# A gather that brings both rows of an expert, and an expert stage that runs by pairs

## The chip, the cores and the metric

The kernel runs on all eight cores of one Trainium2 chip (trn2), two dies of four cores. Each core computes 128 of the 1024 tokens: core i has tokens 128 i to 128 i + 127, with a padded history in front, so that all cores execute the same program and exchange nothing. The metric is the device time of the slowest core in microseconds (us).

## The reference, cut to what matters

The layer is a hybrid block: adaptive layer norm, sparse attention and a gated delta rule side by side, a projection, and then PEER, a mixture over 16384 experts each of which is one row of `u_tab` and one row of `v_tab` (1024 floats, 4 KB, each). The change touches PEER alone. For each token and each of 8 heads:

```
q = (h @ w_query)                                   # 8 heads x 2 halves x 128
s = q . sub_keys                                    # 128 scores per half
s_half, i_half = top_k(s, 16)                       # per half
cand_s, cand_i = top_k(s_half0 + s_half1, 16)       # 16 of 256 sums
expert = i1 * 128 + i2                              # row numbers in the tables
gate = softmax(cand_s)                              # over the 16
act = gelu(u_tab[expert] . h) * gate                # 16 dot products of 1024
y += sum_k act_k * v_tab[expert_k]
out = x + g2 * y
```

So each token needs 8 x 16 = 128 rows of each table, and the rows differ from token to token.

## The kernel before, in words

The work before PEER (norm, projections, attention, delta rule, output projection) takes the first 490 us or so of the span and is not changed. Below, j counts a token's experts from 0 to 127, head h having j = 16 h to 16 h + 15. Tokens lie on the 128 partitions.

**Queries and scores (`search_pe`, L1572; ScalarE in `experts_act`, L1624).** TensorE multiplies by `w_query`, which SP loads as four weight segments, and by the sub-keys, head after head; ScalarE copies each head's scores out of PSUM (L1632, L1635), all eight heads before it does anything else of this stage.

**Search (`experts_dve`, L1653, inner function `search`).** For one head VectorE finds the top 16 of each half, the top 16 sums, and the 16 row numbers (`idx`, L1686), and writes the scores less the maximum (`ce`). It does search(0) and search(1), then for each head h: the 16 dot products u . h2 (L1698, into `dots`), the softmax denominator and gate (L1702 to L1704, after ScalarE's Exp, L1640), act = Gelu(dots) * gate (L1706, after ScalarE's Gelu, L1642), and search(h + 2).

**Gathers (`gather_pool`, L1541).** POOL issues one indirect DMA per expert and table (L1560), each bringing 128 rows of 4 KB, one to a partition: 256 in all, in the order u of head 0, u of head 1, v of head 0, u of head 2, v of head 1, and so on. They go to a ring of 25 slots of 1024 floats a partition: 9 free from the start, 8 after TensorE has done with query segment 1, and 8 after segment 3 (the weights live there until then). A slot is written again when its u row has gone through its dot product (`dot_done`) or its v row through its sum (`y_mm`, `y_own`). POOL issues in order, so that a wait for a slot holds back all gathers behind it.

**Weighted sum (`experts_pe`, L1615).** ScalarE makes, for each expert, the diagonal matrix diag(act_j) from the identity (L1650, four buffers), and TensorE adds diag(act_j) @ v_j to two PSUM banks (L1620); in fp32 that is two matmul calls and four matmul records an expert. ScalarE's order per head is: Exp, Gelu, 16 diagonals. Of the last two heads, every fourth expert (8 in all, `on_dve`, L1531) is instead added by VectorE (L1714, L1717) once all heads' act are done. At the end VectorE adds the residual, half by half (L1726, L1727), and SP stores the result.

The order of all this is written out by hand: each engine runs its own program in order and waits on semaphores.

Of the kernel before, what the change touches and what calls it, by code (L numbers as in the profile page):

```python
# [19 lines left out]
D = 1024  # L20
# [66 lines left out]
def layer(nc, x, valid_in, c_col, w_ada, b_col, b_rows, w_in, q_gain_col, k_gain, w_uv, conv_col, a_log,  # L87
          dt_bias, gdn_gain, w_out, w_query, subT, u_tab, v_tab, out):
    with ExitStack() as ctx:
# [180 lines left out]
        ring += [r.take(D) for _ in range((RT - RX) // D)]  # L270
        EARLY_SLOTS = len(ring)
        r = Region(RW)
        ring += [r.take(D) for _ in range((RX - RW) // D)]
# [1245 lines left out]
        y_own = sem("y_own")  # L1519
# [4 lines left out]
        fetches = [("u", j) for j in range(HEAD_J)]  # L1524
        for h in range(PEER_HEADS):
            if h + 1 < PEER_HEADS:
                fetches += [("u", HEAD_J * (h + 1) + j) for j in range(HEAD_J)]
            fetches += [("v", HEAD_J * h + j) for j in range(HEAD_J)]
        fetch_at = {f: n for n, f in enumerate(fetches)}

        on_dve = [j >= NJ - 2 * HEAD_J and j % 4 == 1 for j in range(NJ)]  # L1531
        on_pe = [j for j in range(NJ) if not on_dve[j]]
        pe_at = {j: n for n, j in enumerate(on_pe)}
        dve_at = {j: n for n, j in enumerate(j for j in range(NJ) if on_dve[j])}

        def row_ready(eng, kind, j):
            n = fetch_at[kind, j]
            eng.wait_ge(row_in[n % RING], 16 * (n // RING + 1))
            return ring[n % RING]

        def gather_pool(pool):  # L1541
            for n, (kind, j) in enumerate(fetches):
                if kind == "u" and j % HEAD_J == 0:
                    pool.wait_ge(idx_done, j // HEAD_J + 1)
                if n == FREE_SLOTS:

                    pool.wait_ge(*released[seg0["query"] + 1])
                if n == EARLY_SLOTS:

                    pool.wait_ge(*released[seg0["query"] + 3])  # L1550
                if n >= RING:
# [8 lines left out]
                pool.indirect_dma_start(  # L1560
                    out=ring[n % RING], out_offset=None, in_=(u_tab if kind == "u" else v_tab)[:, :],
                    in_offset=bass.IndirectOffsetOnAxis(ap=idx[:, j:j + 1], axis=0)).then_inc(row_in[n % RING], 16)
# [52 lines left out]
        def experts_pe(pe):  # L1615
            for n, j in enumerate(on_pe):
                pe.wait_ge(diag_done, n + 1)
                v = row_ready(pe, "v", j)
                for hf in range(2):
                    ins = pe.matmul(bank(hf), diag[n % 4][:, :], v[:, hf * HALF:(hf + 1) * HALF], start=(n == 0),  # L1620
                                    stop=(n == len(on_pe) - 1))
                ins.then_inc(y_mm, 1)

        def experts_act(act):  # L1624
# [12 lines left out]
            for h in range(PEER_HEADS):  # L1637
# [3 lines left out]
                act.wait_ge(dot_done, HEAD_J * (h + 1))  # L1641
                act.activation(gel[:, o], dots[:, o], ACT.Gelu).then_inc(gelu_done, 1)  # L1642
                act.wait_ge(act_ready, h + 1)
                for j in range(HEAD_J * h, HEAD_J * (h + 1)):
                    if on_dve[j]:
                        continue
                    n = pe_at[j]
                    if n >= 4:
# [400 lines left out]
```

## Time and profile before

| | |
|---|---|
| time, median of 3 runs | 962.57 us (962.09 to 963.02) |
| span of the profiled execution (slowest core, 5) | 957.7 us |
| what lies around the span, by the median | 4.9 us |
| spans of the eight cores | 934.9 to 957.7 us |
| TensorE / VectorE / ScalarE / POOL busy | 76% / 60% / 28% / 46% of the span |
| first gather, last gather issued (core 5) | 510.4 us, 937.2 us |
| data moved by DMA in the span | 194.05 MB, mean 203 GB/s |

The profiled execution's own time is not given apart from its span. Times in rows count from the start of the core's span. A share of busy time over the whole span mixes stages; the slices and the windows separate them. The DMA share is the mean busy share of a core's 16 DMA engines. A timeline line gives start, length, engine, source line, operation and, in brackets, how long the engine stood idle before it and what ended this.

### The profile page before, as it was taken

To read this page: it belongs to the slowest core of one execution; us is meant where nothing else is said; L and a number is where in the kernel's file an instruction comes from. 1 tells how busy PE (TensorE), PEld (TensorE's weight loads), DVE (VectorE), ACT (ScalarE), POOL (GpSimd) and SP (SyncE) were. 2 spreads that over 40 slices of the span, in tenths; PEclk is the share of its full clock that TensorE was granted. 3 is DMA by queue.
4 is the path that set the end of the run, shared out by engine and by line. 5 is a ranking of instruction groups with operands and counts; after the bars stand their busy time and mean duration, and the time that the engine had idled before them with its cause. 6 is when DMAs were issued, how large, how long until landed. Compare 5 with 4: busy or idle time off the path is not lost.

```text
span 957.7 us, 9238 instructions; the slowest of 8 cores (934.9 to 957.7 us)
## 1 busy us (share of the span) xinstructions
PE 729.4 (76%) x3120; PEld 462.3 (48%) x3120; DVE 572.5 (60%) x1130; ACT 263.7 (28%) x551; POOL 441.7 (46%) x503
## 2 busy tenths in 40 slices
PE   0689899999898999899996606675875839475667
PEld 0648544455398999886756602232321304132223
DVE  2735759976549998854339583083653829092734
ACT  5412333335434443135330110120212121120221
POOL 6036556620346565410005277456473756557541
PEclk9979999999959999799999757688795968787689
DMA  8944841130422332223186699999999899989993
GB/s 266 308 85 132 260 135 43 38 96 0 106 69 81 98 89 89 88 89 88 45 246 186 206 318 339 334 312 329 316 312 332 280 330 313 334 281 335 327 336 135
DMA packets 71151, 194.05 MB, mean 203 GB/s; under 512 B 10945, under 2 KB 13249, under 8 KB 70977
## 3 DMA queue, kind: packets, MB, share of 16 engines
q0 software_dynamic: 38016, 138.43, 43.9%
q1 hardware_dynamic: 33090, 55.05, 19.2%
q8 instruction: 25, 0.41, 0.2%
q14 instruction: 20, 0.16, 0.1%
HBM read 192.93 MB, written 0.52 MB: 202 GB/s over the span
## 4 chain that ended last, share of the span: by engine, by line
PE 49%; DVE 13%; issue 12%; DMA 11%; POOL 8%; ACT 4%; another core or an unknown queue 3%; SPq 0%; DVEq 0%; ACTq 0%
PE pair L1846 13%; PE pair L1620 12%; POOL arena L1560 8%; DMA arena<-v_tab,idx 6%; PE pair L1135 4%; PE pair L1156 4%; DMA arena<-w_ada 4%; PE pair L1576 3%; PE pair L1450 1%; DVE rows L605 1%; DVE arena L744 1%; DVE top L743 1%; PE pair L1403 1%; DMA arena<-w_in 1%
## 5 line engine op out<-in xcount | busy, mean ns | idle before, releaser
L1620 PE MATMUL pair<-arena,diag 128*128 128x512 f32 x480 | 254.3, 692 | 147.8 <-issue 118.5
L1620 PEld LDWEIGHTS pair<-arena,diag 128*128 128x128 f32 x480 | 103.2, 221 | 298.2 <-issue 289.9
L1560 POOL DMA_INDIRECT arena<-u_tab,idx x128 | 122.0, 953 | 159.0 <-DVE idx L1686 97.1
L1846 PE MATMUL pair<-arena 128*128 128x512 f32 (+3 forms) x560 | 179.1, 480 | 6.1 <-DMA arena<-w_in 4.8
L1560 POOL DMA_INDIRECT arena<-v_tab,idx x128 | 127.0, 992 | 117.0 <-DVE dots L1698 37.0
L1698 DVE CUSTOM_DVE_ANT_0 arena<-arena 128x1024 f32<-128x1024 f32 x128 | 153.7, 1259 | 6.9 <-issue 3.2
L1073 POOL TENSOR_TENSOR arena<-arena,level 128x512 f32<-128x512 f32 x56 | 79.6, 1442 | 122.7 <-PE pair L1135 56.4
L1650 ACT ACTIVATE diag<-ident,act 128x128 f32<-128x128 f32 x120 | 46.0, 399 | 324.7 <-remote 137.9
L1846 PEld LDWEIGHTS pair<-arena 128*128 128x128 f32 x560 | 91.5, 195 | 86.9 <-issue 79.4
L1702 DVE TENSOR_REDUCE gs<-ce 128x1 f32<-128x16 f32 x8 | 1.4, 170 | 177.3 <-ACT ce L1640 94.4
L622 POOL TENSOR_SCALAR arena<-arena,c_sb 128x128 f32<-128x128 f32 x64 | 45.2, 706 | 49.2 <-DMA arena<-w_ada 43.7
L1135 PE MATMUL pair<-arena 128*128 128x64 f32 x384 | 53.0, 294 | 9.4 <-DVE arena L903 5.1
L1135 PEld LDWEIGHTS pair<-arena 128*128 128x128 f32 x384 | 51.2, 212 | 11.7 <-DVE arena L907 5.0
L1156 PE MATMUL pair<-arena 128*128 128x64 f32 x384 | 53.7, 299 | 0.0
L1156 PEld LDWEIGHTS pair<-arena 128*128 128x128 f32 x384 | 51.8, 215 | 0.2
L605 DVE SCALAR_TENSOR_TENSOR rows<-arena,c_sb,rows 128x512 f32<-128x512 f32 x48 | 51.1, 1064 | 0.8
L1790 ACT ACTIVATE arena<-pair 128x512 f32<-128x512 f32 (+3 forms) x32 | 15.9, 499 | 123.7 <-PE pair L1846 123.7
L666 DVE SCALAR_TENSOR_TENSOR arena<-arena,conv_sb 128x1024 f32<-128x1024 f32 (+1 forms) x36 | 37.3, 1036 | 15.9 <-ACT arena L682 14.7
L1576 PE MATMUL pair<-arena 128*128 128x128 f32 x256 | 34.0, 286 | 13.4 <-issue 13.3
L743 DVE MAX8 top<-arena 128x8 f32<-128x1024 f32 x32 | 39.2, 1226 | 0.9
L1576 PEld LDWEIGHTS pair<-arena 128*128 128x128 f32 x256 | 32.2, 203 | 14.7 <-issue 14.7
L744 DVE MATCH_REPLACE8 arena<-top,arena 128x1024 f32<-128x1024 f32 x32 | 38.7, 1208 | 0.0
(271 smaller groups left out, 887.5 us busy)
## 6 DMA issues: line engine op xcount, KB each, us to landing
arena<-w_ada SPq DMA_DIRECT2D x10, 2048.0 KB, 11.3
arena<-w_in SPq DMA_DIRECT2D x6, 2048.0 KB, 10.7
arena<-w_query SPq DMA_DIRECT2D x4, 2048.0 KB, 10.1
arena<-x SPq DMA_DIRECT2D x2, 2048.0 KB, 12.7
arena<-w_ada POOLq DMA_DIRECT2D x8, 512.0 KB, 5.0
arena<-w_out SPq DMA_DIRECT2D x2, 2048.0 KB, 8.5
arena<-u_tab,idx POOLq DMA_INDIRECT x128
arena<-v_tab,idx POOLq DMA_INDIRECT x128
```

Of the source, the lines that this page charges most:

```text
L605: ins = dve.scalar_tensor_tensor(out=row_half(n), in0=w[:, kc, :], scalar=c_sb[:, kc:kc + 1], in1=row_half(n), op0=ALU.mult, op1=ALU.add)
L743: step(dve.max(top8[:, :], score))
L744: step(dve.match_replace(out=score, in_to_replace=top8[:, :], in_values=score, imm_value=TAKEN))
L1073: pool.tensor_tensor(heads(masked), heads(upper[c % 4]), all_heads(level[:, l, :]), ALU.mult).then_inc(d_us, 1)
L1135: ins = pe.matmul(bank(2 * x)[:, h * HALF_P:(h + 1) * HALF_P], masked[:, hcol(h)], even_cols(inv[x][:, hcol(h)], l), start=True, stop=True)
L1156: ins = pe.matmul(bank(2 * x)[:, at:at + HALF_P], invT[(2 * p + x) % 4][:, hcol(h)], n1[x][:, h * HALF_P:(h + 1) * HALF_P], start=True, st ...
L1560: pool.indirect_dma_start(out=ring[n % RING], out_offset=None, in_=(u_tab if kind == "u" else v_tab)[:, :], in_offset=bass.IndirectOffsetO ...
L1576: ins = pe.matmul(q_bank(h, x), w[:, kc, c0:c0 + P], h2T[:, kc, :], start=(kc == 0), stop=(kc == KC - 1))
L1620: ins = pe.matmul(bank(hf), diag[n % 4][:, :], v[:, hf * HALF:(hf + 1) * HALF], start=(n == 0), stop=(n == len(on_pe) - 1))
L1650: act.activation(diag[n % 4][:, :], ident[:, :], ACT.Copy, scale=act16[:, j:j + 1]).then_inc(diag_done, 1)
L1698: dve.tensor_tensor_reduce(out=junk[j % 2], in0=u, in1=h2, scale=1.0, scalar=0.0, op0=ALU.mult, op1=ALU.add, accum_out=dots[:, j:j + 1]).t ...
L1846: ins = pe.matmul(b[:, at:at + wd], stationary(kc), moving(kc), start=(kc == 0), stop=(kc == KC - 1))
```

## The change

The two tables are laid side by side on the host as `uv_tab`, so that a row of 2048 floats (8 KB) holds u and v of one expert. One indirect DMA per expert brings both; the ring has 12 slots of 2048 floats, 4 free at the start, 4 more after query segment 1 and 4 after segment 3. A slot is free again after TensorE's sum of its expert. Gelu, gate product and diagonals follow parts of two experts. VectorE does gate(0) ahead of the first dot product, then for each part: two dot products and the product (`weigh`) of the part before; search(h + 2) stands in the middle of head h, gate(h + 1) at its end. ScalarE does the Exp of head h + 1 at the start of head h, and for each part its Gelu and the diagonals of the part before. TensorE sums all 128 experts.

```diff
-        ring = [r.take(D) for _ in range((RCV - RT) // D)]
-        r = Region(RK)
-        ring += [r.take(D) for _ in range(2)]
+        ring = [r.take(2 * D) for _ in range((RCV - RT) // (2 * D))]
+        ring += [Region(RK).take(2 * D)]
...
         def gather_pool(pool):
-            for n, (kind, j) in enumerate(fetches):
-                if kind == "u" and j % HEAD_J == 0:
+            for j in range(NJ):
+                if j % HEAD_J == 0:
                     pool.wait_ge(idx_done, j // HEAD_J + 1)
-                if n == FREE_SLOTS:
+                if j == FREE_SLOTS:
                     pool.wait_ge(*released[seg0["query"] + 1])
-                if n == EARLY_SLOTS:
+                if j == EARLY_SLOTS:
                     pool.wait_ge(*released[seg0["query"] + 3])
-                if n >= RING:
-                    was, i = fetches[n - RING]
-                    if was == "u":
-                        pool.wait_ge(dot_done, i + 1)
-                    elif on_dve[i]:
-                        pool.wait_ge(y_own, dve_at[i] + 1)
-                    else:
-                        pool.wait_ge(y_mm, pe_at[i] + 1)
+                if j >= RING:
+                    pool.wait_ge(y_mm, j - RING + 1)
                 pool.indirect_dma_start(
-                    out=ring[n % RING], out_offset=None, in_=(u_tab if kind == "u" else v_tab)[:, :],
+                    out=ring[j % RING], out_offset=None, in_=uv_tab[:, :],
...
         def experts_pe(pe):
-            for n, j in enumerate(on_pe):
-                pe.wait_ge(diag_done, n + 1)
-                v = row_ready(pe, "v", j)
+            for j in range(NJ):
+                pe.wait_ge(diag_done, j + 1)
+                uv = row_ready(pe, j)
                 for hf in range(2):
-                    ins = pe.matmul(bank(hf), diag[n % 4][:, :], v[:, hf * HALF:(hf + 1) * HALF], start=(n == 0),
-                                    stop=(n == len(on_pe) - 1))
+                    ins = pe.matmul(bank(hf), diag[j % 4][:, :], uv[:, D + hf * HALF:D + (hf + 1) * HALF],
+                                    start=(j == 0), stop=(j == NJ - 1))
                 ins.then_inc(y_mm, 1)
...
+            def gate_exp(h):
+                o = slice(HEAD_J * h, HEAD_J * (h + 1))
+                act.wait_ge(c_dif, h + 1)
+                act.activation(ce[:, o], ce[:, o], ACT.Exp).then_inc(c_exp, 1)
+            def diagonals(i):
+                act.wait_ge(act_ready, i + 1)
+                for j in parts[i]:
+                    if j >= 4:
+                        act.wait_ge(y_mm, j - 3)
+                    act.activation(diag[j % 4][:, :], ident[:, :], ACT.Copy, scale=act16[:, j:j + 1]
+                                   ).then_inc(diag_done, 1)
+            gate_exp(0)
+            for i, js in enumerate(parts):
+                if i % PARTS_H == 0 and i // PARTS_H + 1 < PEER_HEADS:
+                    gate_exp(i // PARTS_H + 1)
+                o = slice(js[0], js[-1] + 1)
+                act.wait_ge(dot_done, js[-1] + 1)
+                act.activation(gel[:, o], dots[:, o], ACT.Gelu).then_inc(gelu_done, 1)
+                if i:
+                    diagonals(i - 1)
+            diagonals(len(parts) - 1)
...
             search(0)
             search(1)
+            gate(0)
+            for i, js in enumerate(parts):
+                for j in js:
+                    uv = row_ready(dve, j)
+                    if j >= 2:
+                        dve.wait_ge(dot_done, j - 1)
+                    dve.tensor_tensor_reduce(out=junk[j % 2], in0=uv[:, 0:D], in1=h2, scale=1.0, scalar=0.0,
+                                             op0=ALU.mult, op1=ALU.add, accum_out=dots[:, j:j + 1]
+                                             ).then_inc(dot_done, 1)
+                if i:
+                    weigh(i - 1)
+                h, at = divmod(i, PARTS_H)
+                if at == PARTS_H // 2 and h + 2 < PEER_HEADS:
+                    search(h + 2)
+                if at == PARTS_H - 1 and h + 1 < PEER_HEADS:
+                    gate(h + 1)
+            weigh(len(parts) - 1)
             dve.wait_ge(dot_done, NJ)
-            step(dve.tensor_tensor(y_dve, y_dve, rows[:, ROW_G2, :], ALU.mult))
-            step(dve.tensor_tensor(x_own[:, :], x_own[:, :], y_dve, ALU.add))
-            dve.wait_ge(y_mm, len(on_pe))
+            dve.wait_ge(y_mm, NJ)
```

`parts` are the pairs of experts (0, 1), (2, 3), ...; `PARTS_H` is 8. `gate(h)` holds what L1701 to L1704 do, and `weigh(i)` what L1705 and L1706 do, for one part.

## Rows read from the trace of the kernel before

**Rows 1.** The page's slices of the span, 40 equal ones, each 23.9 us.

```profile
PEclk9979999999959999799999757688795968787689
DMA  8944841130422332223186699999999899989993
GB/s 266 308 85 132 260 135 43 38 96 0 106 69 81 98 89 89 88 89 88 45 246 186 206 318 339 334 312 329 316 312 332 280 330 313 334 281 335 327 336 135
```

**Rows 2.** The page's DMA queues: packets, MB, share of 16 engines.

```profile
q0 software_dynamic: 38016, 138.43, 43.9%
```

**Rows 3.** Cores: us from first to last instruction, mean granted TensorE clock.

```profile
core 5: 957.7 us, clock 0.871
...
core 7: 954.4 us, clock 0.859
```

**Rows 4.** Windows of core 0: length, five engines' busy us, clock, DMA share, GB/s.

```profile
700.00:800.00 100.00, 55.88 (x118) 24.31 (x118) 52.77 (x125) 15.80 (x35) 70.90 (x60) 0.76 1.00 325
```

**Rows 5.** Windows of core 5.

```profile
10.00:15.00 5.00, 0.00 (x0) 0.00 (x0) 0.00 (x0) 3.02 (x5) 4.15 (x14) 1.00 1.02 365
20.00:25.00 5.00, 1.09 (x4) 0.72 (x4) 2.91 (x9) 3.60 (x8) 0.00 (x0) 1.00 1.00 327
540.00:550.00 10.00, 9.47 (x84) 9.28 (x84) 3.69 (x8) 1.92 (x5) 0.69 (x1) 1.00 0.17 65
740.00:750.00 10.00, 10.00 (x24) 4.42 (x23) 9.79 (x20) 2.41 (x6) 4.48 (x4) 0.95 0.72 249
850.00:860.00 10.00, 10.00 (x24) 4.41 (x24) 10.00 (x19) 2.38 (x6) 7.32 (x7) 0.99 0.73 235
930.00:935.00 5.00, 5.00 (x13) 2.16 (x12) 4.57 (x5) 1.21 (x3) 4.19 (x4) 1.00 0.62 185
```

**Rows 6.** Windows of core 4.

```profile
10.00:15.00 5.00, 0.00 (x0) 0.00 (x0) 0.00 (x0) 1.04 (x2) 4.15 (x14) 1.00 1.00 350
540.00:550.00 10.00, 0.00 (x0) 0.00 (x0) 8.36 (x30) 4.09 (x8) 7.56 (x9) 0.64 1.01 391
```

**Rows 7.** Timeline of core 5's POOL: start, us, what, idle before and releaser.

```profile
510.42 1.06 POOL L1560 DMA_INDIRECT arena<-u_tab,idx  x1 [97.08 <-DVE idx L1686]
...
530.98 1.01 POOL L1560 DMA_INDIRECT arena<-u_tab,idx  x1 [0.27 <-issue]
549.31 0.93 POOL L1560 DMA_INDIRECT arena<-u_tab,idx  x1 [17.32 <-PE pair L1576]
```

**Rows 8.** Timeline of core 5's ScalarE.

```profile
550.38 0.38 ACT L1635 ACTIVATE arena<-pair 128x256 f32<-128x256 f32 x1 [0.86 <-PE pair L1581]
...
552.08 0.22 ACT L1640 ACTIVATE ce<-ce 128x16 f32<-128x16 f32 x1
...
553.60 0.21 ACT L1642 ACTIVATE gel<-dots 128x16 f32<-128x16 f32 x1
554.13 1.28 ACT L1650 ACTIVATE diag<-ident,act 128x128 f32<-128x128 f32 x4 [0.31 <-DVE act L1706]
```

**Rows 9.** Timeline of core 5's VectorE.

```profile
554.01 0.29 DVE L1659 MAX8 sh<-arena 128x8 f32<-128x128 f32 x1
...
563.44 1.22 DVE L1698 CUSTOM_DVE_ANT_0 arena<-arena 128x1024 f32<-128x1024 f32 x1
...
940.70 1.28 DVE L1714 SCALAR_TENSOR_TENSOR arena<-arena,act 128x1024 f32<-128x1024 f32 x1 [3.21 <-DMA arena<-v_tab,idx]
...
952.46 0.69 DVE L1726 TENSOR_TENSOR arena<-pair,rows 128x512 f32<-128x512 f32 x1 [7.96 <-PE pair L1620]
```

**Rows 10.** Waits on core 5: total us, times, longest.

```profile
ACT diag L1650 <- remote: 137.9, 19, 11.2
```

**Rows 11.** Waits on core 0 from 540 to 960.

```profile
ACT diag L1650 <- PE pair L1620: 315.7, 102, 30.1
```

**Rows 12.** Timeline of core 5's TensorE; an expert is four matmul records.

```profile
599.48 3.78 PE L1620 MATMUL pair<-arena,diag 128*128 128x512 f32 x4 [5.83 <-issue]
...
924.03 28.33 PE L1620 MATMUL pair<-arena,diag 128*128 128x512 f32 x60 [7.26 <-issue]
```

More of the change, by code:

```diff
@@ L87, in layer @@
 def layer(nc, x, valid_in, c_col, w_ada, b_col, b_rows, w_in, q_gain_col, k_gain, w_uv, conv_col, a_log,
-          dt_bias, gdn_gain, w_out, w_query, subT, u_tab, v_tab, out):
+          dt_bias, gdn_gain, w_out, w_query, subT, uv_tab, out):
     with ExitStack() as ctx:
@@ L264, in layer @@
         r = Region(RT)
-        ring = [r.take(D) for _ in range((RCV - RT) // D)]
-        r = Region(RK)
-        ring += [r.take(D) for _ in range(2)]
+        ring = [r.take(2 * D) for _ in range((RCV - RT) // (2 * D))]
+        ring += [Region(RK).take(2 * D)]
         FREE_SLOTS = len(ring)
         r = Region(RX)
-        ring += [r.take(D) for _ in range((RT - RX) // D)]
+        ring += [r.take(2 * D) for _ in range((RT - RX) // (2 * D))]
         EARLY_SLOTS = len(ring)
         r = Region(RW)
-        ring += [r.take(D) for _ in range((RX - RW) // D)]
+        ring += [r.take(2 * D) for _ in range((RX - RW) // (2 * D))]
         RING = len(ring)
@@ L1518, in layer @@
         y_mm = sem("y_mm")
-        y_own = sem("y_own")
         y_step = sem("y_step")
         out_out = [sem(f"out_out{i}") for i in range(2)]
[L1524 to L1539, printed above, removed]
+        PART = 2
+        parts = [range(j, j + PART) for j in range(0, NJ, PART)]
+        PARTS_H = HEAD_J // PART
+        def row_ready(eng, j):
+            eng.wait_ge(row_in[j % RING], 16 * (j // RING + 1))
+            return ring[j % RING]
@@ L1688, in search, with gate @@
                                   ).then_inc(c_dif, 1)
-            search(0)
-            search(1)
-            for h in range(PEER_HEADS):
+            def gate(h):
                 o = slice(HEAD_J * h, HEAD_J * (h + 1))
-                for j in range(HEAD_J * h, HEAD_J * (h + 1)):
-                    u = row_ready(dve, "u", j)
-                    if j >= 2:
-                        dve.wait_ge(dot_done, j - 1)
-                    dve.tensor_tensor_reduce(out=junk[j % 2], in0=u, in1=h2, scale=1.0, scalar=0.0, op0=ALU.mult,
-                                             op1=ALU.add, accum_out=dots[:, j:j + 1]).then_inc(dot_done, 1)
                 dve.wait_ge(c_exp, h + 1)
@@ L1704, in experts_dve, with weigh @@
                 step(dve.tensor_scalar(gate16[:, o], ce[:, o], gs[:, h:h + 1], None, ALU.mult))
[L1705 removed]
+            def weigh(i):
+                o = slice(parts[i][0], parts[i][-1] + 1)
+                dve.wait_ge(gelu_done, i + 1)
                 dve.tensor_tensor(act16[:, o], gel[:, o], gate16[:, o], ALU.mult).then_inc(act_ready, 1)
[L1707 to L1718 removed]
+            search(0)
+            search(1)
+            gate(0)
[11 more added lines that the diff above has]
+                if at == PARTS_H // 2 and h + 2 < PEER_HEADS:
+                    search(h + 2)
+                if at == PARTS_H - 1 and h + 1 < PEER_HEADS:
+                    gate(h + 1)
+            weigh(len(parts) - 1)
             dve.wait_ge(dot_done, NJ)
[L1721 to L1723 removed]
+            dve.wait_ge(y_mm, NJ)
             for hf in range(2):
```

30 lines of the change are left out of this document (3 added, 27 removed).

## The prediction

> **What bounds the kernel now.** I read four views, in this order. First the page's DMA and GB/s slices [rows 1]: from slice 24 to the last but one (551 to 934 us) the DMA engines are 90% busy or more in all but two slices and move 280 to 339 GB/s. That is the stage of the expert gathers, and no other engine stays near its full share there. Its data are 128 experts x 2 tables x 128 tokens x 4096 B = 134.2 MB, most of the 138.43 MB of queue q0 [rows 2]. Second, the cores [rows 3]: the end is set by core 5 (957.7 us), the next is core 7, 3.3 us earlier. Third, the windows. A core whose stage runs undisturbed moves 325 GB/s at a DMA share of 1.00 [rows 4], so the stage costs at least 134.2 / 325 = 413 us. Core 5 instead has holes: a share of 0.17 in 540 to 550, 0.72 in 740 to 750, 0.73 in 850 to 860, 0.62 in 930 to 935 [rows 5]. In the first of these the neighbour, core 4, runs at 391 GB/s [rows 6], so the two share one supply and part of a hole is given back: each at 325 makes 650, while 391 is what one gets nearly alone. Fourth, the timelines of core 5. Its first gather is issued at 510.42 and the last row needed by VectorE lands before 940.70: 430 us, 17 over the 413. After it TensorE works on until 952.46 [rows 9], and the sum, residual and store end the span at 957.7.
>
> The sum is therefore made on core 5: start of the gathers, DMA time, holes, tail. Its span is 957.7, the median of the runs 962.57, so 4.9 us lie around the span; I add these unchanged.
>
> **The change, part by part.**
>
> *Fewer, longer requests.* The bytes are the same. There are 128 indirect DMAs for 256; one takes POOL 0.94 us and the next follows 0.27 us later [rows 7]. Should one of double length take POOL twice as long, its total is what it is now, 2.4 us per expert against 3.2 us of transfer, so POOL hides either way. What matters is the rate of 8 KB rows, which no row shows. The upper end is the tokens' load in 10 to 15, 4 KB rows in order: 365 GB/s on core 5 and 350 on core 4 at once [rows 5, 6], which would bring 413 x (1 - 325/350) = 29 us. The other end is the weights, rows of 512 floats (2 KB) in order: 327 GB/s [rows 5], the same as the gathers: length alone gained nothing there, 0 us. A loss isn't excluded by a row, but the same 4 KB pieces in worse order already reach 325. The nearer row is the gather's own, so I take a small gain, 1.5% or -6 us, and keep 0 and -29.
>
> *A ring of 12 slots of 8 KB for 25 of 4 KB.* Until TensorE has done with the query weights only the first slots are free: POOL issues 17 half-size gathers (8.9 MB) and then waits 17.3 us, to 549.31 [rows 7]; after the change it issues 8 full-size ones, 8.4 MB. The hole at 540 to 550 stays, 0.5 MB longer: +1.6 us.
>
> *The first release.* Now a u slot comes free after its dot product, and VectorE does the first 16 while TensorE still searches. After the change slot 12 waits for TensorE's first expert, and VectorE's gate(0) stands ahead of its first dot product: it needs the Exp, which ScalarE makes only behind its last score copy (550.38), a table load, at 552.08 [rows 8]. So the idle hole of VectorE moves ahead of the dots, with all dots queued behind it. From there: gate 0.9, four dots of 1.2 (1.22 from its row [rows 9]) to 558.0, product and two diagonals 1.0 [rows 8], the first expert at the low clock 3.8 [rows 12], 562.9, gather 2.0: 564.9. The four slots freed at 549.31 carry 4.2 MB, 13 us from about 550.8, so until 563.7. That costs 1.2 us, and some 1 us more for the second expert, which also takes 3.8. Together with the smaller first load +4 us; bounds 0 (if the neighbour gives it all back) and +12 (if TensorE's query stage stretches as more bytes queue beside it). On a core without the hole this work comes earlier than its DMA queue runs dry.
>
> *Gate, Gelu and weights by two experts.* In steady flow the holes at 740, 850 and 930 go. The first two follow ScalarE's Exp of the next head, queued behind the diagonals of this one, so that search and gathers come late; the third is a gather whose slot waits for VectorE's first v row at the end. In the new order the Exp of head h+1 stands at the start of head h, and there is no VectorE sum. Summed from the shares, 2.8 + 2.7 + 1.9 = 7.4 us [rows 5]. What is late next: a search of 9.4 us (554.01 to 563.44 [rows 9]) stands between the dots and holds back all products behind it. Cover: 12 slots x 3.2 = 38 us; a landed row waits for the next part's dots and its sum, about 13 us, and 9.4 for a search, which leaves 15. I take the full -7.4; the other end is 0.
>
> *Instructions added.* 56 more Gelus of 0.21 us and 56 more products: 12 us of ScalarE over 400, hidden beside the transfer. No more table loads, as Exp and Gelu still alternate once per head. The eight experts that VectorE summed go to TensorE: 8 x 1.89 = 15 us [rows 12], also beside the transfer, as 128 x 1.89 = 242 us is under 413.
>
> *The tail.* Now 11.8 us from 940.70 to TensorE's end at 952.46 [rows 9], since TensorE has a queue of experts left. Afterwards: the last dot 1.3, Gelu, product and first diagonal about 1.3 [rows 8], then four experts, because the product of the last part but one is queued behind the last two dots: 4 x 1.89 = 7.6. That is 10.2; at the low clock, 3.78 each [rows 12], 17.7. I take 11.0, -0.8 us, with bounds -1.6 and +5.9. The two 1.2 us steps of VectorE that vanish stood beside TensorE already.
>
> Sum: -6 + 4 - 7.4 - 0.8 = -10.2. Core 5 then ends at 947.5, 3 us before where core 7 ends now, and core 7 has the same start, holes and gains. 962.57 - 10.2 = 952.4 us.
>
> **Rivals.**
>
> *The row length pays in full.* If the cost lies per request and not per byte, more of the 29 us comes; I price it at two thirds of them, -19 instead of -6: 939 us. For it speaks that rows in order reach 350 on both cores of a pair; against it that 2 KB rows in order don't beat 4 KB gathers.
>
> *No gain in rate.* The row is moved as two 4 KB pieces: -4.2 in place of -10.2, 958.4 us. The trace has about one packet per 4 KB row (38016 packets on q0 [rows 2]) and can't show more. The Trainium skill, DMA: Bandwidth & Descriptors, section SWDGE vs HWDGE vs iDMA, has packets at 4096 B preferably, which speaks for this rival.
>
> *The gains cancel.* Holes stay as ScalarE is late anyway and the start costs more: 962 us.
>
> *ScalarE's unexplained waits empty the short ring (the other side).* On core 5 ScalarE stands 19 times, 137.9 us in all, at a diagonal whose input and buffer are long ready, up to 11.2 us at a time [rows 10]; two or three follow each other, once a head, some 22 us. Now they delay only v rows. Afterwards Gelu, diagonal and so each slot's release all pass ScalarE, with half again as many instructions. From the point where one group of them outlasts the 15 to 25 us of cover, the gathers stop. At 4 us for each of 7 groups this is +28: 980 us. Against it: core 0 has none of them, its ScalarE waits at the diagonals for TensorE alone [rows 11], and a hole would go to the neighbour in part.
>
> *TensorE at its low clock.* Two experts, then idle until the next two. At 3.78 each a part takes 7.6 us, over the 6.4 in which two rows land: +1.1 x 64 = +71 us, 1033 us if it held throughout. But then TensorE would have no gaps, and the run of 60 matmuls from 924.03 [rows 12] averages 0.47 us each where the isolated four take 0.94. So it corrects itself, as the slices' granted clock between 0.5 and 0.9 shows it doing now [rows 1]; 1.00 is 2.4 GHz, 0.50 is 1.2. The Trainium skill, TensorE: Matmul & The Clock Gate, Part 1, says that idleness halves the clock and work restores it; by that rule, with which these two rows agree, the low clock would be met again and again here, mostly at a part's start.
>
> **How the numbers follow.** Forecast 952.4: 0.42 (by itself 947 to 959). Row length pays in full, 939: 0.18. No gain in rate, 958.4: 0.12. Cancel, 962: 0.09. ScalarE's waits, 980: 0.16. Low clock, 1033: 0.03. The range 936 to 970 leaves out most of the last two cases and the fast end of the second. 0.2% of 962.6 is 1.9 us, about what a measurement of this kernel tells from no change. Faster by more than this: 0.42 + 0.18 + 0.12 less a little = 0.70; within: 0.10; slower: 0.20.
>
> **What would show it.** Right: on core 5 one GB/s plateau without the 0.72 and 0.73 windows, slightly above 325; POOL's first eight gathers, a wait until TensorE's search ends, four more, and a short wait for TensorE; the first dot right after the Exp at 552; 16 matmuls after the last dot. Wrong: windows in mid-stage with a share under 0.9 (ring too short), TensorE near 1.2 GHz and busy in all of them (clock), the rate at 325 or at 345 (row length), or the hole before 550 much longer than 10 us.

## The result, and the profile after

The changed kernel takes 939.63 us (median of 4 executions, 938.71 to 939.98) where the kernel before takes 962.33 (4 executions, 960.44 to 963.02): a ratio of 0.9766, 95% interval 0.975 to 0.9782, so 22.7 us less. The forecast was 10.2 us less. The direction was right, the size was not, by more than a factor of two. Some executions of these kernels are slower because a whole die of cores is held back; the times given here are medians of the others, so they can differ by one or two us from those that an expectation quotes.

The page of the kernel after, lines that answer to [rows 1] and [rows 2] (40 slices of 23.4 us; queue: packets, MB, share of 16 engines):

```profile
PEclk9869999999968999969999978989797988799898
DMA  8953770130040343225046999999999999999992
GB/s 250 308 114 113 187 239 22 29 129 1 21 158 1 91 123 100 84 74 148 14 135 185 313 338 332 339 333 335 334 336 335 335 334 335 334 337 328 338 339 75
...
q0 software_dynamic: 19584, 138.42, 44.2%
```

From slice 23 (516 us) to the last but one every DMA digit is a 9, and from slice 24 on GB/s is flat at 328 to 339 where it went up and down between 280 and 339 before. The bytes of q0 are the same. Its packets fell by 18432: 16384, one for each of the 128 x 128 row pairs, and 16 for each of the 128 requests that are gone. An 8 KB row therefore travels as one packet.

The cores, which answer to [rows 3]:

```profile
core 3: 937.8 us, clock 0.908
...
core 5: 932.0 us, clock 0.918
```

The cores now lie within 8.5 us of each other (929.3 to 937.8) and core 3 ends last; before it was core 5 at 957.7. In spans that is 19.9 us. Core 5 itself goes from 957.7 to 932.0. Windows of core 3 (columns as in [rows 4]; the last two are DMA share and GB/s):

```profile
520.00:540.00 20.00, 15.28 (x132) 14.89 (x132) 4.69 (x13) 6.34 (x13) 7.69 (x8) 0.98 1.00 309
540.00:560.00 20.00, 16.22 (x31) 7.08 (x32) 18.38 (x54) 3.69 (x13) 7.14 (x7) 0.76 0.99 336
560.00:880.00 320.00, 215.03 (x411) 85.45 (x409) 178.95 (x460) 57.60 (x174) 111.83 (x104) 0.87 0.99 335
```

No hole is left: from 570 to 900 no 10 us window of any core is under 0.96. The share of 0.17 before 550 is gone as well as the 0.72 and 0.73 of mid-stage [rows 5]. POOL on core 3, to hold against [rows 7]:

```profile
513.53 1.06 POOL L1543 DMA_INDIRECT arena<-uv_tab,idx  x1 [97.06 <-DVE idx L1677]
...
523.82 0.94 POOL L1543 DMA_INDIRECT arena<-uv_tab,idx  x1 [0.27 <-issue]
534.84 0.94 POOL L1543 DMA_INDIRECT arena<-uv_tab,idx  x1 [10.08 <-PE pair L1559]
...
538.46 0.94 POOL L1543 DMA_INDIRECT arena<-uv_tab,idx  x1 [0.27 <-issue]
547.83 0.94 POOL L1543 DMA_INDIRECT arena<-uv_tab,idx  x1 [8.44 <-PE pair L1603]
```

Eight gathers, a wait until TensorE's search ends, four more, a short wait for TensorE's first experts. The release that came at 549.31 on core 5, 38.9 us after its first gather, comes here at 534.84, 21.3 us after it, and before the queue is empty; on core 5 of the changed kernel it comes 19.6 us after (511.40 to 530.99). A request of 8 KB rows takes POOL the same 0.94 us as one of 4 KB. The end of the span, VectorE on core 3, answers to [rows 9]:

```profile
921.75 1.23 DVE L1701 CUSTOM_DVE_ANT_0 arena<-arena 128x1024 f32<-128x1024 f32 x1 [1.27 <-DMA arena<-uv_tab,idx]
...
923.26 0.16 DVE L1691 TENSOR_TENSOR act<-gel,gate 128x2 f32<-128x2 f32 x1 [0.20 <-ACT gel L1639]
932.51 0.69 DVE L1717 TENSOR_TENSOR arena<-pair,rows 128x512 f32<-128x512 f32 x1 [9.09 <-PE pair L1603]
```

The slowest core of each, core 5 before against core 3 after, with the same cuts:

| part | before, core 5 | after, core 3 | difference |
|---|---|---|---|
| first gather issued | 510.42 | 513.53 | +3.1 |
| first gather to last row used | 430.3 | 408.2 | -22.1 |
| of it, 134.2 MB at the undisturbed rate | 412.9 (325 GB/s) | 400.6 (335 GB/s) | -12.3 |
| of it, holes and the start's lower rate | 17.4 | 7.6 | -9.8 |
| last row to TensorE's end | 11.8 | 10.8 | -1.0 |
| behind that | 5.2 | 5.3 | +0.1 |

The first row is no effect of the change: over the eight cores the first gather lies between 505.5 and 515.8 before and between 508.5 and 515.2 after.

### The profile page after: what moved, and what is told of

Its sections match the earlier page's. It is cut to its first block, busy times and chain, and to the rows that moved or that the text cites. A ratio compares the mean times of both kernels' runs of the same rounds, so it can differ in the third digit from the quotient of the medians.

```text
span 937.8 us, 9330 instructions; the slowest of 8 cores (929.3 to 937.8 us)
## 1 busy us (share of the span) xinstructions
PE 739.6 (79%) x3152; PEld 463.7 (49%) x3152; DVE 564.8 (60%) x1176; ACT 264.1 (28%) x613; POOL 330.1 (35%) x375
## 4 chain that ended last, share of the span: by engine, by line
PE 47%; DMA 29%; DVE 15%; issue 4%; ACT 3%; SPq 1%; another core or an unknown queue 0%; POOL 0%; POOLq 0%; DVEq 0%; ACTq 0%
DMA arena<-uv_tab,idx 25%; PE pair L1837 14%; PE pair L1603 9%; PE pair L1134 4%; PE pair L1155 4%; PE pair L1559 3%; DMA arena<-w_ada 3%; PE pair L1449 1%; DVE arena L1701 1%; DVE rows L604 1%; DMA arena<-w_in 1%; DVE arena L743 1%; DVE top L742 1%; PE pair L1402 1%; SPq L1909 1%
## 5 line engine op out<-in xcount | busy, mean ns | idle before, releaser
L1603 PE MATMUL pair<-arena,diag 128*128 128x512 f32 x512 | 269.4, 681 | 127.2 <-ACT diag L1630 127.2
L1543 POOL DMA_INDIRECT arena<-uv_tab,idx x128 | 137.7, 1076 | 344.3 <-PE pair L1603 223.8
L1701 DVE CUSTOM_DVE_ANT_0 arena<-arena 128x1024 f32<-128x1024 f32 x128 | 155.3, 1223 | 163.6 <-DMA arena<-uv_tab,idx 163.5
L1603 PEld LDWEIGHTS pair<-arena,diag 128*128 128x128 f32 x512 | 107.3, 217 | 288.6 <-ACT diag L1630 170.2
L1837 PEld LDWEIGHTS pair<-arena 128*128 128x128 f32 x560 | 90.8, 193 | 87.3 <-issue 78.4
L1639 ACT ACTIVATE gel<-dots 128x2 f32<-128x2 f32 x64 | 13.0, 203 | 313.5 <-DVE dots L1701 313.5
L1134 PEld LDWEIGHTS pair<-arena 128*128 128x128 f32 x384 | 51.3, 212 | 11.6 <-DVE arena L906 5.0
L1155 PEld LDWEIGHTS pair<-arena 128*128 128x128 f32 x384 | 51.8, 215 | 0.2
L1781 ACT ACTIVATE arena<-pair 128x512 f32<-128x512 f32 (+3 forms) x32 | 15.9, 499 | 123.4 <-PE pair L1837 123.4
L665 DVE SCALAR_TENSOR_TENSOR arena<-arena,conv_sb 128x1024 f32<-128x1024 f32 (+1 forms) x36 | 37.2, 1034 | 15.9 <-ACT arena L681 14.8
L1630 ACT ACTIVATE diag<-ident,act 128x128 f32<-128x128 f32 x128 | 43.6, 387 | 3.8 <-PE pair L1603 3.6
L546 PE MATMUL pair<-ident,arena 128*128 128x128 f32 x64 | 13.7, 403 | 32.5 <-DVE arena L517 23.4
L622 POOL TENSOR_TENSOR rows<-rows,arena 128x128 f32<-128x128 f32 x64 | 33.0, 515 | 5.3
L1020 ACT ACTIVATE arena<-pair 128x256 f32<-128x256 f32 x48 | 18.4, 384 | 55.7 <-PE pair L1134 55.5
## 6 DMA issues: line engine op xcount, KB each, us to landing
arena<-uv_tab,idx POOLq DMA_INDIRECT x128, 23.4
```

Of the source, the lines that this page charges most:

```text
L1134: ins = pe.matmul(bank(2 * x)[:, h * HALF_P:(h + 1) * HALF_P], masked[:, hcol(h)], even_cols(inv[x][:, hcol(h)], l), start=True, stop=True)
L1155: ins = pe.matmul(bank(2 * x)[:, at:at + HALF_P], invT[(2 * p + x) % 4][:, hcol(h)], n1[x][:, h * HALF_P:(h + 1) * HALF_P], start=True, st ...
L1543: pool.indirect_dma_start(out=ring[j % RING], out_offset=None, in_=uv_tab[:, :], in_offset=bass.IndirectOffsetOnAxis(ap=idx[:, j:j + 1], a ...
L1603: ins = pe.matmul(bank(hf), diag[j % 4][:, :], uv[:, D + hf * HALF:D + (hf + 1) * HALF], start=(j == 0), stop=(j == NJ - 1))
L1630: act.activation(diag[j % 4][:, :], ident[:, :], ACT.Copy, scale=act16[:, j:j + 1]).then_inc(diag_done, 1)
L1701: dve.tensor_tensor_reduce(out=junk[j % 2], in0=uv[:, 0:D], in1=h2, scale=1.0, scalar=0.0, op0=ALU.mult, op1=ALU.add, accum_out=dots[:, j: ...
```

## The experiments

Theory A: the request does it. Rows of 8 KB move faster per byte, and perhaps the smaller number of requests takes something away. Theory B: the order does it (two experts at a time, Exp ahead, no VectorE sum), and the length of a row nothing. Twelve kernels were run. The rate named "plateau" is the GB/s of the window 560 to 880, for each of the eight cores.

**e1: the gathers split again, the new order kept**

```diff
-  pool.indirect_dma_start(out=ring[j % RING], in_=uv_tab, ...).then_inc(row_in[j % RING], 16)
+  for x, tab in enumerate((u_tab, v_tab)):
+      pool.indirect_dma_start(out=ring[j % RING][:, x * D:(x + 1) * D], in_=tab, ...).then_inc(row_in[j % RING], 16)
```

> The changed kernel with one edit undone: each expert's two 4 KB rows come with two requests from two tables into the same slot, everything else (slots, order of Gelu, gate and sum by two experts, sum on TensorE) as in the changed kernel. Theory A (the length of a request's row carries the gain): the plateau goes back from 331 to 336 GB/s to about 325 GB/s, which is 413 - 401 = 12 us for 134.2 MB, and the stalls of the kernel before (holes before 550, ScalarE's waits of some 11 us that the trace puts down to nothing local) come back for 0 to 9 us more: 950 to 962 us. Theory B (the new order and steadier flow carry it, the length of a row nothing): 938 to 943 us, plateau above 331 GB/s.

Measured: 973.89 us, ratio 1.0134 (1.0093 to 1.0175), slower than the kernel before and 34 us over the changed one. Plateaus 315 to 322 GB/s, mean 318.4, against 334 to 336, mean 335.3, in the changed kernel. Windows of core 5 of e1:

```profile
520.00:560.00 40.00, 20.00 (x117) 17.82 (x117) 8.76 (x21) 7.61 (x19) 15.61 (x17) 0.70 0.73 226
560.00:880.00 320.00, 209.76 (x401) 84.99 (x401) 178.69 (x473) 56.83 (x167) 206.29 (x195) 0.83 0.98 315
```

and a window of its core 4:

```profile
850.00:860.00 10.00, 9.80 (x20) 4.43 (x21) 9.68 (x21) 5.69 (x14) 4.85 (x5) 0.84 0.71 224
```

Theory B is dead: the new order with 4 KB rows gains nothing. The stage as a whole is about as full as before (share 0.98 to 0.99 from 560 to 880, where before had 0.96 to 1.00), and core 5 has lost its windows of 0.72 and 0.73; but single holes remain elsewhere (0.71 on core 4 here, 0.82 on core 1 in 630 to 640), the early hole is there on cores 4 to 7 (0.72 to 0.76), and each byte is slower. By the plateaus the rate alone is 134.2/318.4 - 134.2/335.3 = 21 us of the 34. Theory A's own figure, 12 us, was too small, as the rate fell below the 325 of before. The rest, 13 us, is not taken apart; the early hole alone, a quarter of 40 us, could be 10 of it. The waits of core 5 of e1 (total us, times, longest) show the stalls that no local event ends:

```profile
PEld pair L1605 <- issue: 211.1, 451, 10.3
ACT gel L1641 <- issue: 104.3, 19, 8.0
```

In the changed kernel TensorE's longest such wait at the experts is 0.5 us, and the second line doesn't exist.

**e2: the kernel before, whole sum on TensorE**

```diff
-  on_dve = [j >= NJ - 2 * HEAD_J and j % 4 == 1 for j in range(NJ)]
+  on_dve = [False] * NJ
```

(VectorE's two additions at the end go too.)

> The kernel before with one part of the change alone: the last two heads' quarter of experts that VectorE summed goes to TensorE as the others do, and VectorE's sum and its additions at the end are gone. Theory A: the transfers set the end, so VectorE's load before it is covered; only the few operations behind the last matmul go, 962 - 1 to 2 = 960 to 962 us. Theory B (VectorE's sum held slots and so made the holes of the last third): the shares of 0.62 and 0.73 in the last third rise to 0.95 or more and the time is 953 to 957 us.

Measured: 982.94 us, ratio 1.0236 (1.0176 to 1.0296): slower, which neither theory had. VectorE's timeline on core 5 of e2:

```profile
943.46 0.17 DVE L1702 TENSOR_REDUCE gs<-ce 128x1 f32<-128x16 f32 x1 [27.78 <-ACT ce L1640]
...
945.05 0.17 DVE L1706 TENSOR_TENSOR act<-gel,gate 128x16 f32<-128x16 f32 x1 [0.96 <-ACT gel L1642]
975.93 0.69 DVE L1722 TENSOR_TENSOR arena<-pair,rows 128x512 f32<-128x512 f32 x1 [30.70 <-PE pair L1620]
```

With 16 experts to a step, the last head's Exp stands behind the diagonals of the head before, and those behind TensorE, which has four experts more in each of the last two heads. The gate comes at 943.46 where it came at 926.59 in the same core's trace before, and then 16 experts take 30.7 us where VectorE's help left 24.3 (928.18 to the final read at 952.46, [rows 9]). The later gate (16.9 us) and the longer sum (6.4 us) make up 23.3 of the 23.5 us by which the core's span grew. So the sum on TensorE alone is a loss. In the changed kernel, with steps of two, TensorE also sums all 128 and no such wait stands at the end.

**e3: rows in order instead of the chosen ones**

```diff
+  step(pool.iota(idx[:, :], [[P, NJ]], base=0, channel_multiplier=1))
-  dve.tensor_copy(idx[:, h * PEER_TOPK:(h + 1) * PEER_TOPK], expert[:, :]).then_inc(idx_done, 1)
+  dve.tensor_copy(cab[:, 0, :], expert[:, :]).then_inc(idx_done, 1)
```

> The changed kernel with the row numbers replaced by fixed ones that follow each other (partition p of gather j takes row 128 j + p), so it leaves out that the chosen experts' rows are fetched; amounts and order of all work stay. If the places of the rows in memory set the rate (random rows of 8 KB cost something that rows side by side do not), the rate rises from 335 to over 345 GB/s and the time falls by 12 us or more, to below 928 us. If the rate is set by the bytes and the pair of cores that share the memory, it stays at 331 to 336 GB/s and the time at 937 to 942 us.

Measured: 940.03 us, ratio 0.9777 (0.974 to 0.9814), plateaus 337 to 339 GB/s. Less than 1% in rate, nothing in time: the places of 8 KB rows hardly matter.

**e4, e8, e11: the last experts one at a time**

```diff
-  parts = [range(j, j + PART) for j in range(0, NJ, PART)]
+  parts = [range(j, j + PART) for j in range(0, NJ - 4, PART)] + [range(j, j + 1) for j in range(NJ - 4, NJ)]
+  LATE = len(parts) - 4            # from here weigh(i) and diagonals(i) follow at once, not one part later
```

(e8 and e11 have 8 in place of 4.)

> The changed kernel with its last four experts in parts of one each, whose product with the gate and diagonals follow at once behind the Gelu. Behind the last landing (921.75 in the profile of the changed kernel) there are then one dot of some 1.2 us, Gelu, product and one diagonal of some 0.6 us together, 2 matmuls of some 1 us, in place of the 16 matmuls of 8.83 us: the stretch from last landing to TensorE's end falls from 10.8 to about 4 to 6 us and the time by 5 to 7 us, to 933 to 935 us. Rival: single experts cost more round trips between VectorE and ScalarE than they save matmuls, the stretch stays at 9 to 11 us and the time within 2 us of 939.6 us.

> The changed kernel with its last eight experts (e4: four) as parts of one whose product and diagonals follow at once. In e4 TensorE still ran without a gap behind the last landing, because it had a backlog of the last parts of two (stretch of 6.0 us on core 0 and 8.9 us on core 3). With eight singles the backlog is worked off between landings of 3.1 us: stretch of about 3.5 to 4 us and 933 to 936 us. If the backlog comes from TensorE's speed itself, no more than e4: 936 us.

> The kernel of e8 again (last eight experts as parts of one), in more rounds, since its interval was wide. If the tail is shorter by what e8's profile shows (last landing to TensorE's end 3.9 us in place of 8.6 to 10.8), it is 932 to 935 us; if e8's time was luck, 936 to 940 us.

Measured: e4 936.15 us, ratio 0.9744 (0.9717 to 0.977); e8 932.63, ratio 0.9712 (0.9639 to 0.9785); e11 930.82, ratio 0.9694 (0.9638 to 0.9751). From the last dot's start to the read of TensorE's sum the eight cores take 9.05 or 10.8 us in the changed kernel, 4.2 to 7.8 in e4 and 4.24 or 4.25 on each core in e8 and e11. (Two slips: e4's core 3 shows 7.75, not 8.9 as e8's expectation says, and the changed kernel's cores 9.05 to 10.8, not from 8.6 as e11's says.) TensorE on core 5 of e11:

```profile
900.16 17.11 PE L1604 MATMUL pair<-arena,diag 128*128 128x512 f32 x36 [2.96 <-ACT diag L1631]
917.66 1.98 PE L1604 MATMUL pair<-arena,diag 128*128 128x512 f32 x4 [0.39 <-ACT diag L1631]
920.16 1.98 PE L1604 MATMUL pair<-arena,diag 128*128 128x512 f32 x4 [0.51 <-ACT diag L1631]
922.60 1.98 PE L1604 MATMUL pair<-arena,diag 128*128 128x512 f32 x4 [0.46 <-ACT diag L1631]
```

TensorE works off its backlog before the last landings; from then on each expert waits only for its own row. This is the fastest kernel of the study. Against the changed kernel e8 and e11 gain 7.0 and 8.8 us by the medians, 5 and 7 by the ratios, and the tail is 4.8 to 6.5 us shorter. Their plateaus are also higher than e4's (338 to 340 against 334 to 336 GB/s), which the edit can't explain, as it starts behind that window; e7, measured beside e8, has 337 on average. The runs were taken on more than one chip, and a few us between them are not the edit's.

**e5: the same 8 KB rows, 64 to a request**

```diff
+  for k, x in enumerate((slice(0, 64), slice(64, P))):
+      pool.indirect_dma_start(out=ring[j % RING][x, :], in_=uv_tab, ... idx[0:64, (j ^ k):(j ^ k) + 1] ...)
```

> The changed kernel with each request for 128 rows of 8 KB cut into two requests for 64 rows of 8 KB: 256 requests as with separate tables, 16384 packets as in the changed kernel. It leaves out that partitions 64 to 127 get their own experts' rows (they take rows of the lower half's numbers). Separate tables with 4 KB rows (e1) lost 34 us against the changed kernel. If the number of requests on GpSimd (256 in place of 128) costs that, this run loses most of it too: 960 us or more, with TensorE's and ScalarE's unexplained waits back on cores 4 to 7 and the plateau near 322 GB/s. If the length of a row (the number of packets) costs it, this run stays at 938 to 945 us with 331 to 336 GB/s and none of those waits.

Measured: 1136.01 us, ratio 1.1829 (1.1757 to 1.1901). Core 0 of e5:

```profile
600.00:1000.00 400.00, 236.40 (x340) 90.36 (x340) 155.63 (x405) 47.80 (x144) 177.58 (x172) 0.75 1.02 226
```

All 16 DMA engines are busy and move 226 GB/s instead of 335. Neither theory had this, and it hides the question: at such a rate the queue can't run dry. It only shows that 256 requests of 64 partitions each cost a third of the rate of 128 requests of 128.

**e6: 8 slots for 12**

```diff
+  ring = ring[:8]
   RING = len(ring)
```

> The changed kernel with 8 slots in place of 12. Theory A (the queue stays full while 6 or more slots are under way; a part of two holds its slots for some 9 us, 3 slots' worth at 3.1 us each): 8 slots leave about 5 requests under way, the share stays at 0.97 or more and the time within 4 us of 939.6 us. The rival of the prediction that the short ring runs empty: each expert's slot is taken for landing (some 20 us at 335 GB/s with a full queue), dot, Gelu and matmuls, so with 8 the share falls to about 0.9 or below and the time rises by 20 us or more, to over 960 us.

Measured: 973.11 us, ratio 1.0124 (1.0075 to 1.0173). Windows of core 3 of e6:

```profile
540.00:560.00 20.00, 12.93 (x24) 5.39 (x24) 10.93 (x22) 3.66 (x11) 5.62 (x6) 0.74 0.52 189
600.00:800.00 200.00, 121.92 (x225) 48.47 (x224) 110.62 (x301) 31.71 (x98) 58.80 (x57) 0.85 0.90 306
```

The rival's picture, at 8 slots: a hole while TensorE's first experts are awaited, and a share of 0.90. The mechanism of a short ring is real; 12 slots are past its point, 8 are not.

**e7: steps of four**

```diff
-  PART = 2
+  PART = 4
```

> The changed kernel with Gelu, gate and weighted sum following four experts at a time instead of two. The tail from the last landing to TensorE's end grows from 10.8 us to about 18 us (32 matmuls in place of 16 behind the last part, 0.43 us each), and 12 slots still cover a part held for some 18 us: 945 to 950 us with the rate as before at 331 to 336 GB/s. If the held slots empty the queue, holes show in the stages (share below 0.95) and the time passes 955 us.

Measured: 952.12 us, ratio 0.9897 (0.9838 to 0.9956), between the two expectations. The tail is 15.9 to 17.6 us, 6.9 more than with steps of two, which is half of the 12.5 us lost. For the other half stand shares of 0.85 to 0.95 in 520 to 560: the first slots come back too late, POOL's thirteenth gather after a wait of 13 us for TensorE's first experts where it was 8.4. From 560 to 880 the share is 0.98 or 0.99 on all cores, so 12 slots cover steps of four there.

**e9, e10: 256 requests, but rows of 8 KB**

```diff
   pool.indirect_dma_start(out=ring[j % RING], in_=uv_tab, ...).then_inc(row_in[j % RING], 16)
+  pool.indirect_dma_start(out=tiny[0:128, j % RING, :], in_=tiny_tab, ...).then_inc(row_in[j % RING], 16)
```

(e10: tiny[0:16, ...].)

> The changed kernel with a second request per expert, of 128 rows of only 64 bytes, from a small table of its own: 256 requests and 32768 packets as with separate tables (e1), but the large rows stay 8 KB long and the bytes grow by 0.8 per cent. If the length of a row sets the rate, it stays at 333 to 339 GB/s and the time at 939 to 946 us (1 MB more is 3 us). If the number of packets or of requests sets it, and makes the waits that nothing local ends, the rate falls to about 320 GB/s, the share in 540 to 560 on cores 4 to 7 falls to 0.5 to 0.8, and the time goes to 960 to 975 us as in e1.

> The same with the second request cut to 16 rows of 64 bytes: 256 requests, but 18432 packets, near the changed kernel's 16384. If e9 loses and the number of packets is what loses, this run is back at 939 to 943 us. If the number of requests on GpSimd is it, this run loses as much as e9. If e9 loses nothing, this loses nothing either.

Measured: e9 958.06 us, ratio 1.0 (0.9953 to 1.0047). The hole holds back all the cores of one die, and not in the trace alone: in another execution, of 956.0 us, cores 0 to 3 have spans of 948.5 to 953.9 and cores 4 to 7 of 931.9 to 936.3. The six executions of e10 lie too far apart for a ratio (951.88 to 1034.11), and its trace alone is used. On q0 both have 23680 packets: a small request of 128 rows of 64 bytes counts as many as one of 16 rows, 32, and e9's expectation of 32768 was wrong. e10 therefore tells nothing on packets. Core 0 of e9, windows:

```profile
520.00:560.00 40.00, 20.96 (x111) 17.06 (x111) 10.94 (x23) 8.61 (x22) 18.69 (x17) 0.66 0.74 228
560.00:880.00 320.00, 210.97 (x419) 84.36 (x418) 182.82 (x483) 57.59 (x172) 235.46 (x207) 0.89 0.99 334
```

This splits the gain. The plateaus stay at 327 to 336 GB/s (mean 332.5; e10 328 to 337): the rate goes mainly with the length of the row (318.4 in e1), and little with the number of requests. Little is not nothing: e11, measured beside e9 with 128 requests, has 338.5 on average in the same window, which is 7 us over the 134.2 MB, beside the 3 us of the small rows' own bytes. The early hole is back, on cores 0 to 3 (0.70 to 0.74; e10 0.66 to 0.74), while cores 4 to 7 have 0.99. Timeline of core 0 of e9, TensorE:

```profile
514.45 2.40 PE L1563 MATMUL pair<-arena 128*128 128x128 f32 x20
517.64 0.50 PE L1563 MATMUL pair<-arena 128*128 128x128 f32 x3 [0.80 <-issue]
519.04 0.39 PE L1563 MATMUL pair<-arena 128*128 128x128 f32 x2 [0.91 <-issue]
...
532.26 1.22 PE L1568 MATMUL pair<-arena 128*128 128x128 f32 x4 [9.59 <-ACT arena L1619]
```

ScalarE, for which TensorE waits in the last of these lines:

```profile
531.82 0.38 ACT L1619 ACTIVATE arena<-pair 128x256 f32<-128x256 f32 x1 [9.19 <-remote]
```

and POOL:

```profile
528.28 0.94 POOL L1547 DMA_INDIRECT tiny<-tiny_tab,idx  x1 [0.30 <-issue]
545.95 0.94 POOL L1544 DMA_INDIRECT arena<-uv_tab,idx  x1 [16.72 <-PE pair L1563]
```

On this core most of the delay is ScalarE's, which stands 9.13 and 9.19 us at two score copies for nothing local. In the trace of the kernel before it is TensorE itself that stands, in the timeline of core 5:

```profile
519.31 0.27 PE L1576 MATMUL pair<-arena 128*128 128x128 f32 x1 [0.27 <-issue]
520.77 0.27 PE L1576 MATMUL pair<-arena 128*128 128x128 f32 x1 [1.19 <-issue]
...
534.66 0.37 PE L1576 MATMUL pair<-arena 128*128 128x128 f32 x1 [1.09 <-issue]
```

Nine single matmuls of the search, 1.45 to 2.9 us apart, from 519 to 535, while POOL issues 17 requests from 510.42 to 531 [rows 7]. POOL's next request waits for exactly this search.

**e12: the small requests, but not during the search**

```diff
+  if j >= EARLY_SLOTS:
       pool.indirect_dma_start(out=tiny[0:128, j % RING, :], in_=tiny_tab, ...).then_inc(row_in[j % RING], 16)
```

> The kernel of e9 (a second, small request per expert) without the small requests of the first eight experts, so that as in the changed kernel only 8 requests, not 16, go out while TensorE still works on the search. If it is those requests that make TensorE's stalls (4 to 12 gaps per core between 515 and 556 on one die in e9) and so the hole in the transfers, stalls and hole vanish (share 0.97 or more in 520 to 560 on all cores) and the time falls from e9's 959.7 to 943 to 948 us. If the small requests cost all along the stage, the hole may go but the time stays above 952 us; if something else than these requests makes the hole, both stay.

Measured: 943.01 us, ratio 0.9848 (0.9788 to 0.9907). Core 3 of e12, windows:

```profile
520.00:560.00 40.00, 30.51 (x162) 21.55 (x163) 23.11 (x67) 10.29 (x27) 20.05 (x21) 0.87 0.99 323
560.00:880.00 320.00, 212.23 (x406) 85.04 (x405) 178.36 (x457) 57.74 (x171) 232.77 (x202) 0.86 1.00 334
```

and its TensorE and POOL:

```profile
520.28 0.71 PE L1569 MATMUL pair<-arena 128*128 128x128 f32 x4 [1.42 <-issue]
...
525.05 0.71 PE L1569 MATMUL pair<-arena 128*128 128x128 f32 x4 [0.48 <-issue]
```

```profile
523.64 0.94 POOL L1544 DMA_INDIRECT arena<-uv_tab,idx  x1 [0.27 <-issue]
535.86 0.94 POOL L1544 DMA_INDIRECT arena<-uv_tab,idx  x1 [11.29 <-PE pair L1564]
```

The share is 0.97 or more on all cores and few short stalls are left in the search. The eight requests taken out of it are worth 958.1 - 943.0 = 15 us (the ratios, 1.0 and 0.985, say the same). The first expectation held. The other 120 small requests cost 943.0 - 939.6 = 3.4 us by the medians and 8 us by the ratios (0.985 against 0.977, each with its interval), where the bytes, 1 MB, make 3 (estimated from 335 GB/s); a few us for the requests themselves are not excluded.

The delay can be read on every core as the time from the first gather to the request that waited for the search. Where nothing stalls it is 19.6 us (cores 4 to 7 of the changed kernel and of e12). With 16 requests ahead of it the stalled die has 36.7 to 37.7 us in e9 and 36.9 to 37.8 in e1, with the 17 of the kernel before 27.9 to 39.5; with 8, it still has 21.3 to 24.8 in the changed kernel and 21.9 to 24.8 in e12. So eight requests are not free, but the 2 to 5 us that they cost the search end before the queue is empty.

Behind the search the stalls go on in e12, and cost nothing. A wait of core 3:

```profile
ACT gel L1644 <- issue: 102.6, 20, 11.4
```

Twenty times ScalarE stands for nothing that the profile shows, as in e1, and the share from 560 to 880 is 1.00 all the same: 12 slots carry the gathers over it.

## Why the prediction was right or wrong

The direction, the transfer as what sets the time, and the order of events on POOL and VectorE were right. The size was missed in two steps of the sum.

1. *Rate of 8 KB rows, -6 us: mis-sized.* Measured -12.3 (325 to 335 GB/s), within its bounds of 0 and -29. The forecast put the weight on the nearest row, the gather's own rate, and on 2 KB rows in order that did no better. But order hardly matters at 8 KB (e3), and at this length each byte is cheaper (e1 against e9: 318 to 333 GB/s on average, both with 256 requests). Its price per step is not the same everywhere: against the short rows in the new order it is 21 us.

2. *"The hole at 540 to 550 stays, 0.5 MB longer: +1.6 us": wrong.* It went. The step took TensorE's late end of the search as given and only counted what the ring could carry until then. But POOL's requests cause most of the lateness: 16 or 17 of them during the search stall TensorE or ScalarE on one die and end the search late, by 17 to 18 us in e1 and e9 and by 8 to 20 us before; 8 make it 2 to 5 us (after, e12). The trace of before has TensorE's trickle and POOL's burst at the same microseconds; the forecast used only POOL's side of it. This is the loop that it missed: requests delay the search, the search delays the release, the release starves the queue.

3. *Start, +4 us; mid-stage holes, -7.4 us.* Both lie in the one measured -9.8 and can't be taken apart in the trace of after. The first dot does come right behind the Exp (538.52 behind 537.60 on core 3) and the mid-stage windows of 0.72 and 0.73 are gone, as forecast. That the new order removes them, as the forecast had it, is not shown: e1, with the order alone, still has 0.71 on core 4. Why they went stays open. Steps 2 and 3 together were -3.4 and came to -9.8.

4. *Tail, 11.0 us: right.* Measured 10.8, with 16 matmuls, at a granted clock partly low (8.83 us on core 3, 7.13 on core 0). It was not seen as the lever that it is: 4.24 is reached by e8.

5. *Instructions added, hidden: right.* POOL too: the doubt whether a request of double length costs double is settled at 0.94 us.

One reading beside the sum is wrong: 947.5 is 6.9 us before core 7's end of 954.4, not 3. No term hangs on it.

The sum as it should have stood, from the table: +3.1 - 12.3 - 9.8 - 1.0 + 0.1 = -19.9 of spans, and 2.8 more in the medians: 962.33 lies 4.6 us above the profiled span before, 939.63 lies 1.8 above it after. This 2.8 has no cause in the traces.

The rivals. "Row length pays in full" (939 us) named the time that came, but not its cause: it wanted -19 from the rate alone, which gave -12.3; the rest is the hole. It was right that the cost does not lie in bytes only. "No gain in rate" fell on the row that it rested on: a row is one packet, not two. The Trainium skill, DMA: Bandwidth & Descriptors, section SWDGE vs HWDGE vs iDMA, has a packet at no more than 4096 B preferably; here 8 KB packets moved at 335 GB/s and 4 KB ones at 318 to 325 on average, so the measurement decides against it. "The gains cancel" fell. "ScalarE's unexplained waits empty the short ring": such waits are gone from the changed kernel, and where they are back with the same 12 slots, on core 3 of e12 (20 times, up to 11.4 us), the share stays 1.00, so it fell; e6 shows what a ring that is too short costs here, 973 us at 8 slots, by another cause. "Low clock": not seen; the mean granted clock rose from 0.87 to 0.91 on the cores that end last.

Between the two factors the whole result reads so, with ratios to the kernel before: order alone 1.013 (e1); order and long rows, but 256 requests 1.000 (e9); and with 8 requests during the search 0.985 (e12); no small requests at all 0.977; short tail 0.969 (e11).

**What stays open.** Why requests stall TensorE and ScalarE on one die and not on the other: it was die 1 in the traces of before and e1, and die 0 in those of after, e9, e10 and e12. It is not the program: the kernel before, run beside e1, has its longest mean spans on cores 5 and 7 (956 and 957 us; cores 0 to 3 943 to 948), and run on another chip beside e9, on cores 0 to 3 (948 to 955; cores 4 to 7 940 to 946). Why e1's plateau is 2% under that of before with rows of the same length; that it alternates between two tables is a guess that wasn't tried. Whether the stalls go with the requests or with the packets of the queue that belong to each (16 per request): both changed together in every run. Why e5's halves are slow.

## What to carry to other kernels

Where a stage is bound by gathers from tables with the same index, lay the tables side by side, so that one request brings one longer row, and see what a burst of requests does to the other engines: TensorE's single matmuls with "issue" gaps between them, or ScalarE's waits on "remote", while POOL issues were an effect here (e9 against e12), not background. A coarse step (16 experts) can be broken into small ones only with enough slots to cover it, and a change that loses alone (the sum on TensorE, +22 us in e2) can be part of one that gains, so try parts of a change in both orders. When a transfer sets the end, cut the last steps to one unit each: a tail 4.8 to 6.5 us shorter here for a few lines.

## What the hardware showed that was not expected

- Rows of 8 KB moved at 335 GB/s per core with all cores streaming (337 in order, e3), rows of 4 KB at 318 (e1) to 325 (before) on average. The Trainium skill, DMA: Bandwidth & Descriptors, section Bandwidth, has about 358 for each core of a pair that both stream; the nearest that a plateau came is 341, on core 5 of e7.
- An indirect request costs GpSimd 0.94 us with 4 KB rows, with 8 KB rows and with 64 B rows alike (e9).
- Two requests for 64 partitions each in place of one for 128 dropped the rate from 335 to 226 GB/s with all DMA engines busy (e5).
- Sixteen indirect requests in a row, 1.2 us apart, delayed TensorE's and ScalarE's search on the cores of one die by 17 to 18 us (e1, e9); eight delayed it by 2 to 5 us (after, e12).
